# The sums of the down projection's weight and activation blocks made by accumulating DMAs

**Profile.** The page is one execution under the profiler, slowest core; times in us unless marked ns, Lnnn a source line. Parts: engine busy times, 40 slices in busy tenths (PEclk is TensorE's granted clock), DMA queues, the critical chain, the costliest instruction groups (busy, mean ns, idle before and its releaser), DMA issues.

```text
span 1254.3 us, 21565 instructions
## 1 busy us (share of the span) xinstructions
PE 1222.4 (97%) x8924; PEld 1211.9 (97%) x8924; DVE 882.0 (70%) x1058; ACT 454.4 (36%) x658; POOL 629.8 (50%) x380
## 2 busy tenths in 40 slices
PE   7999999999999999999999999999999899999997
PEld 7999999999999999999999999999999899999996
DVE  6795698828646545685765587775765899889645
ACT  5613311425222234543333343433343342334322
POOL 2322112121222122456666676666666988988824
PEclk9999999999999999989999999999999999999997
DMA  9269522155154454313223322132312732242203
GB/s 329 89 148 168 112 96 65 60 122 165 47 176 138 133 163 155 113 35 98 73 77 130 102 69 85 52 102 70 101 40 99 251 127 69 103 137 69 68 2 139
DMA packets 142987, 137.24 MB, mean 109 GB/s; under 512 B 10640, under 2 KB 123408, under 8 KB 142896
## 3 DMA queue, kind: packets, MB, share of 16 engines
q1 hardware_dynamic: 141744, 135.90, 35.7%
q10 hardware_dynamic: 1152, 0.06, 0.1%
HBM read 99.02 MB, written 33.65 MB: 106 GB/s over the span
## 4 chain that ended last, share of the span: by engine, by line
PE 82%; DVE 11%; issue 4%; ACT 1%; DMA 1%; POOL 1%; SPq 0%; DVEq 0%; POOLq 0%; ACTq 0%
PE psum L939 34%; PE psum L748 29%; PE psum L997 11%; PE psum L1014 2%; DVE acc L1582 2%; DVE S L1582 2%; DVE low_of L1582 1%; DVE raw_at L1582 1%; PE psum L768 1%; DVE sc_a L1582 1%; DVE sc_b L1582 1%; DMA xs<-in_x_turned 1%; PE psum L1030 1%; PE psum L860 1%; POOL w_lo L1481 1%
## 5 line engine op out<-in xcount | busy, mean ns | idle before, releaser
L1481 POOL TENSOR_TENSOR w_lo<-stage,w_hi 128x1024 fp32r<-128x1024 f32 (+1 forms) x44 | 106.5, 2422 | 385.3 <-ACT w_hi L1072 374.1
L939 PE MATMUL psum<-low_of,w_hi 128*128 128x264 f32 x1176 | 239.1, 285 | 0.0
L939 PEld LDWEIGHTS psum<-low_of,w_hi 128*128 128x128 f32 x1176 | 182.7, 188 | 0.0
L748 PE MATMUL psum<-x_hi,w_hi 128*128 128x352 f32 x720 | 155.0, 324 | 1.1 <-DVE UP L1582 0.5
L748 PE MATMUL psum<-x_hi,w_lo 128*128 128x352 f32 x720 | 154.2, 323 | 0.0
L748 PE MATMUL psum<-x_lo,w_hi 128*128 128x352 f32 x720 | 154.2, 323 | 0.0
L1582 DVE TENSOR_TENSOR acc<-psum,acc 128x528 f32<-128x528 f32 (+2 forms) x164 | 107.4, 674 | 46.1 <-PE psum L997 36.4
L939 PE MATMUL psum<-hi_a,w_hi 128*128 128x264 f32 x672 | 137.0, 285 | 0.0
L939 PE MATMUL psum<-hi_a,w_lo 128*128 128x264 f32 x672 | 135.8, 283 | 0.0
L748 PEld LDWEIGHTS psum<-x_hi,w_hi 128*128 128x128 f32 x720 | 121.5, 188 | 2.0 <-issue 1.0
L1501 POOL TENSOR_TENSOR w_lo<-pair_y,w_hi 128x512 fp32r<-128x512 f32 x55 | 86.8, 1577 | 72.6 <-ACT w_hi L1290 66.2
(11 more groups left out here) (342 smaller groups left out, 2638.2 us busy)
## 6 DMA issues: line engine op xcount, KB each, us to landing
f_scratch<-gs SPq DMA_DIRECT2D x44, 264.0 KB, 2.1
f_raw<-f_scratch SPq DMA_DIRECT2D x11, 1056.0 KB, 5.2
stage<-in_w_in SPq DMA_DIRECT2D x22, 512.0 KB, 4.8
pair_y<-in_w_ffn_gate SPq DMA_DIRECT2D x22, 512.0 KB, 5.1
stage<-in_w_ffn_up SPq DMA_DIRECT2D x22, 512.0 KB, 4.7
pair_y<-in_w_ffn_down SPq DMA_DIRECT2D x10, 512.0 KB, 4.2
stage<-in_w_ffn_down SPq DMA_DIRECT2D x10, 512.0 KB, 4.1
xs<-in_x_turned SPq DMA_DIRECT2D x8, 528.0 KB, 7.8
```

Source lines behind the costliest of these rows:

```text
L748: mm = pe.matmul(banks[:, b, 0:BLK], w[:, slot, col:col + P], x[:, k, b * BLK:(b + 1) * BLK], start=(i == 0 and step == 0), stop=(i == len ...
L939: mm = pe.matmul(out[:, b, :], w[:, slot, k * P:(k + 1) * P], x[:, b * HB:(b + 1) * HB], start=(first and k == 0 and step == 0), stop=(k = ...
L1481: pool.tensor_tensor(to[:, slot, 0:cols], stage[:, slot, 0:cols], hi[:, slot, 0:cols], ALU.subtract).then_inc(lo_ready, 1)
```

**Timings so far.**

- median of 3 runs: 1256.5 us (1253.31 to 1257.98)
- the profiled execution: 1256.12 us, span 1254.3 us
- busy, share of the span: TensorE 97%, VectorE 70%, GpSimd 50%, ScalarE 36%
- granted clock, mean: 0.989 of full speed
- chain that ended last: TensorE 82%, VectorE 11%
- DMA packets on queues of GpSimd: none

**Computes.**

```python
n2 = rmsnorm(h, g_ffn[l])
h = h + (jax.nn.silu(n2 @ w_ffn_gate[l]) * (n2 @ w_ffn_up[l])) @ w_ffn_down[l]   # D_FF 2816 -> D_MODEL 1024
y = rmsnorm(h, g_final)
```

**Patch.** From the second group on, each sum is made in two steps: one operand is copied by a plain DMA (`load_sums`, `load_bases`) to where the sum is to stand, and a DMA issued by GpSimd (`accum_op=ALU.add`) adds the other. As such a DMA only adds, subtractions are turned into additions by keeping some operands with the opposite sign: f's quarters are stored negated in places (`turned`), T2 and B21 are negated when their high and low parts are made, and C11 and C12 subtract the products. The first group and its two duos keep their sums on the engines, now with additions. The order of the highs and lows in a group has T3 before T2.

```diff
-DOWN_LOWS = (B11, B21, B22, T1, T2, T3, T4)
+DOWN_LOWS = (B11, B21, B22, T1, T3, T2, T4)
+NEGATED = (T2, B21)
...
+        def turned(c, q):
+            return c + 1 < N_GU and quarter(q)[1] == c % 2
...
+            def load_sums(d):
+                g, st = d // 2, duo_st(d)
+                for i, (m, h) in ((1, (1, 0)), (2, (0, 0)), (5, (0, 1))):
+                    c0 = (d % 2) * 4 * P + 2 * m * P
+                    sp.dma_start(duo_raw(d, i).rearrange("p (k n) -> p k n", k=2),
+                                 w_d[:, 4 * g + 2 * h:4 * g + 2 * h + 2, c0:c0 + 2 * P]).then_inc(sum_in[st], 16)
+            def load_bases(g):
+                for j, h, t in ((T1, 0, 1), (T3, 0, 1), (T2, 1, 1), (T4, 1, 0)):
+                    r0 = (4 * g + 2 * h) * P
+                    sp.dma_start(down_raw(g, j), f_dram[r0:r0 + 2 * P, t * HALF:(t + 1) * HALF].rearrange(
+                        "(k p) t -> p k t", p=P)).then_inc(t_base, 16)
...
             load_f(1)
+            sp.wait_ge(prod_done, PB_DOWN)
+            load_bases(1)
             for g in range(GROUPS - 1):
                 for d in (2 * g + 2, 2 * g + 3):
                     sp.wait_ge(prod_done, duo_done(d - 2, 1, 6))
                     load_duo(d)
+                    load_sums(d)
                     if d % 2 == 0:
                         if g + 2 < GROUPS:
                             load_f(g + 2)
                         else:
                             load_last_f()
+                    elif g + 2 < GROUPS:
+                        load_bases(g + 2)
...
+            def add_block(g, j):
+                if j in (T1, T3):
+                    h = int(j == T3)
+                    r0 = (4 * g + 2 * h) * P
+                    pool.wait_ge(t_base, 64 * g)
+                    src = f_dram[r0:r0 + 2 * P, h * HALF:(h + 1) * HALF].rearrange("(k p) t -> p k t", p=P)
+                else:
+                    pool.wait_ge(t_sum[T1 if j == T2 else T2], 16 * g)
+                    src = down_raw(g, T1 if j == T2 else T2)
+                pool.dma_start(down_raw(g, j), src, accum_op=ALU.add).then_inc(t_sum[j], 16)
...
             def duo_low(d):
...
+                if d and d % 2 == 0:
+                    add_block(d // 2, T4)
                 pool.wait_ge(pair_in[st], 32 * (N_GU + d // 2 + 1))
...
-                pool.tensor_tensor(s1, a21, a22, ALU.add).then_inc(sums_ready, 1)
-                pool.wait_ge(sums_ready, s0 + 1)
-                pool.tensor_tensor(s2, s1, a11, ALU.subtract).then_inc(sums_ready, 1)
-                pool.tensor_tensor(a21, a11, a21, ALU.subtract).then_inc(sums_ready, 1)
-                pool.wait_ge(sums_ready, s0 + 2)
-                pool.tensor_tensor(s3, a12, s2, ALU.subtract).then_inc(sums_ready, 1)
-                pool.wait_ge(sums_ready, s0 + 4)
+                if d < 2:
...
+                else:
+                    pool.wait_ge(sum_in[st], 48 * (d // 2))
+                    pool.dma_start(s1, a22, accum_op=ALU.add).then_inc(summed[0], 16)
+                    pool.dma_start(a21, a11, accum_op=ALU.add).then_inc(summed[2], 16)
+                    pool.wait_ge(summed[0], 16 * (d - 1))
+                    pool.dma_start(s2, s1, accum_op=ALU.add).then_inc(summed[1], 16)
+                    pool.wait_ge(summed[2], 16 * (d - 1))
                 for i in range(7):
+                    if d >= 2 and i == 1:
+                        pool.wait_ge(summed[1], 16 * (d - 1))
+                        pool.dma_start(s3, s2, accum_op=ALU.add).then_inc(summed[3], 16)
+                    if d >= 2 and i == 2:
+                        pool.wait_ge(summed[3], 16 * (d - 1))
                     pool.wait_ge(piece_hi, f + i + 1)
                     raw = duo_raw(d, i)
                     pool.tensor_tensor(duo_low_at(d, i), raw, duo_hi(7 * d + i), ALU.subtract).then_inc(piece_lo, 1)
+                    if d % 2 and d + 1 < DUOS:
+                        for j in {1: (T1, T3), 4: (T2,)}.get(i, ()):
+                            add_block(d // 2 + 1, j)
...
-                tt_(out, couple(src), out, ADD).then_inc(down_added, 1)
+                tt_(out, out, couple(src), SUB if q in (C11, C12) else ADD).then_inc(down_added, 1)
```

More of the change, by code:

```diff
@@ L431, in hybrid_layer @@
         down_t, down_hi_ready, down_lo_ready = sem("down_t"), sem("down_hi_ready"), sem("down_lo_ready")
+        t_base, t_sum = sem("t_base"), {j: sem(f"t_sum{j}") for j in (T1, T2, T3, T4)}
         last_in, t_hi_ready, t_lo_ready = sem("last_in"), sem("t_hi_ready"), sem("t_lo_ready")
@@ L436, in hybrid_layer @@
         small_out = sem("small_out")
+        sum_in, summed = [sem("sum_in0"), sem("sum_in1")], [sem(f"summed{n}") for n in range(4)]
         xt_in = [sem(f"xt_in{k}") for k in range(KD)]
@@ L637, in load_f @@
                 if g:
-                    sp.wait_ge(down_t, 4 * g)
+                    sp.wait_ge(down_t, 4)
                     sp.wait_ge(down_lo_ready, 7 * (g - 1) + (3 if g > 1 else 5))
@@ L704, in load_last_f @@
             def load_last_f():
-                sp.wait_ge(down_t, 4 * GROUPS)
                 sp.wait_ge(down_lo_ready, 7 * (GROUPS - 1) + 3)
@@ L1297, in duo_high @@
                 if i in sums:
-                    act.wait_ge(sums_ready, 4 * (N_PAIR + d) + sums[i])
+                    if d < 2:
+                        act.wait_ge(sums_ready, 4 * (N_PAIR + d) + sums[i])
+                    else:
+                        act.wait_ge(summed[sums[i] - 1], 16 * (d - 1))
                 if n < 8:
@@ L1362, in down_high @@
                 if j in (T1, T2, T3, T4):
-                    act.wait_ge(down_t, 4 * g + {T1: 1, T2: 2, T3: 3, T4: 4}[j])
+                    if g:
+                        act.wait_ge(t_sum[j], 16 * g)
+                    else:
+                        act.wait_ge(down_t, {T1: 1, T2: 2, T3: 3, T4: 4}[j])
                 act.wait_ge(f_in[0], 16 * (g + 1))
@@ L1375, in down_high @@
                     act.wait_ge(prod_done, PB_DOWN)
-                act.activation(down_hi(g, j), down_raw(g, j), ACT.Copy).then_inc(down_hi_ready, 1)
+                act.activation(down_hi(g, j), down_raw(g, j), ACT.Copy,
+                               scale=-1.0 if j in NEGATED else 1.0).then_inc(down_hi_ready, 1)
             def out_tile(n):
@@ L1434, in _ @@
                     down_high(g + 1, B22)
+                if r == 3 and group:
+                    down_high(g + 1, T4)
                 if u and duo:
@@ L1440, in _ @@
                 if group:
-                    for j in ((B11,), (T1,), (T2, T3, T4), ())[r]:
+                    for j in ((B11,), (T1,), (T3, T2), ())[r]:
                         down_high(g + 1, j)
@@ L1536, in duo_low @@
                     pool.wait_ge(f_out, 64 * N_GU)
-                pool.tensor_tensor(s1, a21, a22, ALU.add).then_inc(sums_ready, 1)
-                pool.wait_ge(sums_ready, s0 + 1)
-                pool.tensor_tensor(s2, s1, a11, ALU.subtract).then_inc(sums_ready, 1)
-                pool.tensor_tensor(a21, a11, a21, ALU.subtract).then_inc(sums_ready, 1)
-                pool.wait_ge(sums_ready, s0 + 2)
-                pool.tensor_tensor(s3, a12, s2, ALU.subtract).then_inc(sums_ready, 1)
-                pool.wait_ge(sums_ready, s0 + 4)
-                for i in range(7):
+                if d < 2:
+                    pool.tensor_tensor(s1, a21, a22, ALU.add).then_inc(sums_ready, 1)
+                    pool.wait_ge(sums_ready, s0 + 1)
+                    pool.tensor_tensor(s2, s1, a11, ALU.add).then_inc(sums_ready, 1)
+                    pool.tensor_tensor(a21, a11, a21, ALU.add).then_inc(sums_ready, 1)
+                    pool.wait_ge(sums_ready, s0 + 2)
+                    pool.tensor_tensor(s3, a12, s2, ALU.add).then_inc(sums_ready, 1)
+                    pool.wait_ge(sums_ready, s0 + 4)
+                else:
+                    pool.wait_ge(sum_in[st], 48 * (d // 2))
[4 more added lines that the diff above has]
+                    pool.wait_ge(summed[2], 16 * (d - 1))
+                for i in range(7):
+                    if d >= 2 and i == 1:
[3 more added lines that the diff above has]
+                        pool.wait_ge(summed[3], 16 * (d - 1))
                     pool.wait_ge(piece_hi, f + i + 1)
@@ L2121, in times @@
                 dve.wait_ge(f_scaled, 4 * c + q)
-                tt_(at_quarter(gs, q), at_quarter(gs, q), x, MUL).then_inc(f_ready, 1)
+                if turned(c, q):
+                    dve.scalar_tensor_tensor(at_quarter(gs, q), at_quarter(gs, q), -1.0, x, MUL, MUL).then_inc(f_ready, 1)
+                else:
+                    tt_(at_quarter(gs, q), at_quarter(gs, q), x, MUL).then_inc(f_ready, 1)
             def scale_up(c):
@@ L2153, in up_take, with down_sum @@
                 dve.wait_ge(f_scaled, 4 * c + C21)
-                tt_(b2(at_quarter(gs, C21)), couple(qb), b2(at_quarter(gs, C21)), MUL).then_inc(c_taken, 1)
-                dve.wait_ge(c_taken, 4 * p + C21)
[L2157 to L2165, removed]
```

(45 more changed lines are left out.)

**Effect.** Change in run time: +5.9%.

The changed kernel takes 1328.49 us (median of 4 runs, 1325.35 to 1334.25) against 1254.9 us: a ratio of 1.0591, with a 95% interval of 1.0545 to 1.0637. That is 73.6 us slower, and outside the predicted range.

The account below looks back on a forecast made before the run. TensorE was taken to bound the down groups, busy 219.23 of 228 us. A gain of 2 to 4 us against 0 to 10 us of late weight sums gave 1258 us, with 8 chances in 10 between 1249 and 1279.

Parts of the forecast that it names:

- the 16 activation sums: Down groups: taking these sums, about 34 us of work, from VectorE was to gain 2 to 4 us.
- The chain of weight sums: Down groups: each duo's three dependent sums were to land just in time or 1 to 2 us late, 0 to 10 us.
- the estimated 9 us: A duo's load in the down groups, with three more copies in front, 1.75 MB instead of 1 MB.
- a 256 KB accumulation: One link of a duo's weight sums, put at 3 to 4 us; three were to take 10 to 12 us.
- 20 to 22: Time in us from a duo's load to its third weight sum, against about 20.6 us for the duo computing meanwhile.
- The sign turns: The two engines' added sign turns were to replace operations of the same size.
- The ceiling of 8.8 us on any gain: Down groups: TensorE is busy 219.23 of 228 us, so a perfect change could give at most about 8.8 us.

**Why the prediction was wrong.**

It forecast 1258 us, no change within half a per cent; the kernel takes 1328.5 us.

**The main cause.** Each activation sum is now a transfer that GpSimd issues in order and that may start only when the one it builds on has landed: the copied operand, then T1, T2, T4, with GpSimd's own lows in between. VectorE may make T1's low only when T2's sum has landed. In the group taken from the trace T2's sum landed 41 us after the group's start, and VectorE's in-order queue had come to T1's low at 29.5 us. VectorE was held 49.9 us in four such waits, its adds from PSUM with it; TensorE waited 50.5 us for its adds, 38.3 us of them in these holds and 11.0 us at B11's low, which the change had moved forward; a group took 62.5 us instead of 43.0. With the activation sums alone made by DMAs the kernel took 1330.6 us, all of the loss; with them put back on VectorE it took 1276.7 us. With GpSimd's weight sums kept on the engine, issuing the same transfers ahead of the lows gave 1311.6 us, and moving VectorE's lows one output tile later as well gave 1279.3 us. So, with the weight sums on GpSimd, it is the place of the issue and of the consumer, not the bytes, that cost 51 of these 75 us.

**The step that failed: the 16 activation sums (T1 to T4 in four groups) were counted only as work taken from VectorE, worth 2 to 4 us of gain.** That relief came (VectorE is busy 42.8 us less in the down groups), but was worth nothing. The prediction did not follow the sums to the engine that reads them: when T1, T2 and T4 land, and what VectorE's in-order queue does until then. VectorE's new list of lows, which asks for T1 in the third of a group's four output tiles, showed the deadline, and GpSimd's list showed T2's issue behind five lows of a duo.

**The chain of weight sums: right in mechanism, mis-sized.** The three sums of a duo that wait for each other were put at 0 to 10 us over eight duos. Alone it costs 21.3 us (1276.7 against 1255.4 us). The load took about the estimated 9 us (1051.88 to 1060.91), and a 256 KB accumulation took 3.3 us when little else was moving, as estimated; but beside three of the four even duos 2.1 MB of f are loaded at the same time: two accumulations of each took 7 to 10 us, the third sum came 29 to 31 us after the load instead of 20 to 22, and TensorE waited 4.7 to 5.7 us. Beside the fourth, with half of that load, it came after 20.8 us. The prediction had left that load out.

**The two halves don't add.** 75 us and 21 us alone make 73.6 us together, as both delay the same groups. Taking VectorE's hold away from the changed kernel, by later lows, left 1320.9 us: the weight sums queue on GpSimd behind T4's sum, which waits for T2's, and TensorE then waited 45.1 us in 13 waits that each ended 0.1 us after one of GpSimd's weight lows. Issuing T2's sum earlier in the changed kernel, alone, left 1323.9 us.

**The clock was left out.** The prediction priced waits at their own length. When TensorE resumed after a wait of 9.82 us, the granted clock was 0.50 (1095.7 to 1100.8 us), the lower of its two levels of 1.2 and 2.4 GHz, and a pair of matmuls took 0.64 us instead of 0.40. Over the stretch of the down groups it was 0.88 instead of 0.99, which made the same matmuls 18.7 us longer, a quarter of the loss.

**What held.** The sign turns cost nothing visible (a low with a factor of -1 took 1.25 us, as one without, and the part before the down groups ends within 0.6 us of where it did). The ceiling of 8.8 us on any gain wasn't put to the test.

**Still open.** Of the 25 us that stay with the issue ahead and the lows late, two lows of VectorE that took 9.75 and 9.93 us (below) account for 13.1 us of TensorE's waits; that GpSimd blocked them is read from the trace and wasn't tried. The issue ahead and the later lows weren't tried together in the changed kernel, with its weight sums by DMA. How much the 20.2 us that GpSimd waits between T1's issue and T3's cost by themselves wasn't tried.

**What to carry to other kernels.**

When work leaves an engine for a DMA, write down for each result when it lands and when the first in-order queue asks for it; a relieved engine that has to wait in its queue is worse than a busy one. A chain of dependent DMAs costs a landing for each link, and if one queue issues two chains, each waits for the other's links: compare the length of that queue's list with the time of the stage (here 62 against 43 us). Price a long stall of TensorE above its length: here the clock fell in it, and the same matmuls took 18.7 us more.

**What the runs showed of the hardware that was not expected.**

GpSimd did not issue a second block accumulation from DRAM while the first was in flight: between T1's issue and T3's it waited 5.5 us for nothing that the profile names, four times (20.2 us). T3's issue began 0.3 us after T1 had landed each time, as at 1080.03 (ScalarE's high of T1 starts at 1079.73). T2's, from SBUF, was issued while T3's was still moving. Why is not shown. Too little room for descriptors (the kernel reserves `dynamic_dma_scratch_size=1024`) is a guess; a larger room wasn't tried.

VectorE seems to have been shut out by a run of GpSimd operations. With the activation sums issued ahead and the lows late, two lows took 9.75 and 9.93 us, where one mostly takes 1.25 to 2.4 us. GpSimd and VectorE in that trace:

```profile
1109.13 1.56 POOL L1570 DMA_DIRECT2D raw_at<-f_scratch  x1
1109.53 9.75 DVE L1633 TENSOR_TENSOR hi_b<-f_raw,hi_b 128x1056 fp32r<-128x1056 f32 x1
1109.87 2.15 POOL L1595 TENSOR_TENSOR odd_low<-sums_odd,w_hi 128x512 fp32r<-128x512 f32 x1
...
1116.11 2.04 POOL L1595 TENSOR_TENSOR stage_low<-stage,w_lo 128x512 fp32r<-128x512 f32 x1
1117.31 1.71 POOL L1570 DMA_DIRECT2D op_raw<-raw_at  x1
...
1160.32 9.93 DVE L1633 TENSOR_TENSOR low_of<-f_raw,low_of 128x1056 fp32r<-128x1056 f32 x1
```

Each ended 0.3 us after the end of a run of six lows and an issue on GpSimd (1119.02, and 1169.99 for the second), and TensorE waited 6.45 and 6.65 us for the adds behind them. The Trainium skill (SBUF — State Buffer, Who interferes with whom) says that a VectorE instruction with two inputs in SBUF contends with a GpSimd instruction that reads SBUF, that the ports the two share are an exclusive lock, and that the order of issue decides who is blocked. The trace agrees that VectorE is blocked and not slowed: GpSimd's lows began one about every 1.25 us all the while. But VectorE's low had begun first by the records (1109.53 against 1109.87), though GpSimd's times are rough, and it stayed blocked over six operations in a row, not one.

An accumulation's time to landing depends on what else moves: by group of issues, the changed kernel's medians are 3.3 us to 7.2 us for 256 KB and 5.1 to 10.6 us for 528 KB. The Trainium skill (DMA: Bandwidth & Descriptors, Anatomy of one DMA) gives 2.0 us plus the bytes at 436 GB/s for a DMA that GpSimd issues, by which an estimate is 2.6 us for 256 KB and 3.2 us for 528 KB. No accumulation of these runs came that low: the shortest took 3.2 and 4.5 us.
